# Casts on ScalarE at the end of attention, scan chunks gated as they complete, modulation and stores on GpSimd in the expert loop

## The chip, the core and the metric

The kernel runs on one core of one Trainium2 chip. Its engines run side by side and meet at semaphores: TensorE (PE, matmuls into eight PSUM banks), VectorE (DVE), ScalarE (ACT), GpSimd (POOL, no access to PSUM) and SyncE (SP, which only issues DMAs here). The core has 16 DMA engines, used by the queues of SP, ACT and POOL. The metric is device microseconds of one launch.

## What is computed

One layer of a diffusion backbone, float32, with 512 latent tokens, 256 context tokens and 1024 channels:

```python
hl = modulate(rmsnorm(xl, g_norm_mix), mod_l[0], mod_l[1])          # adaLN, mod = silu(c) @ w_ada + b_ada
u = hl @ w_in                                                        # q,k,v,o, x,B,C,z,dt, pool, merge gates
mlstm = mlstm_out(mlstm_fwd + mlstm_bwd, o, norm_g)                  # 4 heads, both directions
ssd = rmsnorm((ssd_fwd + ssd_bwd + d_skip * x) * silu(z), norm_g)    # chunked scan, state passed on
ol = (sigmoid(merge_gates) * (branches @ w_branch)).sum() @ w_out
xl = xl + mod_l[2] * ol
hl = modulate(rmsnorm(xl, g_norm_ffn), mod_l[3], mod_l[4])
y = sum over a token's 2 of 32 experts: w * (silu(h @ w_gate[e]) * (h @ w_up[e])) @ w_down[e]
out = rmsnorm(xl + mod_l[5] * y, g_final)
```

## The kernel before

Each engine has one program, written out by hand in its own block; the order on an engine is the order of the lines, and waits on semaphores tie the engines together. There is no planner.

**Matmuls in three parts.** The large projections keep float32 accuracy by splitting weights and activations into a high part (a cast to fp32r) and a low part (the rest). `tile_w3` (line 881) does one 128-column tile of a weight: 24 matmuls of 512 columns, high x high, high x low and low x high for eight blocks of K. The high part of a weight tile is cast by VectorE (`high_weights`, line 1560) into one of four slots of `w_high`, the high part of an operand by `high_operand` (line 1564, counter `op_hi`). POOL makes the low parts, `low_weights` (line 563) and `low_operand` (line 570, counter `op_lo`). Weights come in chunks of 512 columns through a ring of two; SP refills a half when TensorE has done with it (`release`). "Units" number the weight tiles: k, q, o, mg1, wb1, B, C, x, mg2, wb2, pa, mg0, wb0, wo.

**Attention** (mLSTM, four heads, two directions). TensorE computes scores (line 944) and weighted sums (`weigh`, line 957) into three banks in turn. ACT copies scores and makes exponentials (lines 1372 to 1389). VectorE multiplies them (`weights`, line 1739) and reads the sums (`outputs`, lines 1748 to 1755, counter `av_read`); a bank is free again when its sum was read. In the last head VectorE stands before `outputs(3, 0)` in a wait for the last scores and then runs eight `high_operand(h_high1, hT, m)` and four `high_weights("o", m)`. After `outputs` follow ACT's squares (1403), the norm, and on TensorE the o projection, which needs `op_lo` at 8.

**Scan** (SSD). After four intra-chunk steps TensorE runs ten state steps `n`, both directions in turn. Each has POOL's product `xw` (line 693), TensorE's chunk-state matmuls (line 1090), one row and one column of the later modulation (lines 791, 797; ACT reads them in 1442 and 1447), and from n = 4 on the matmuls from the state (line 1082, at the end 1102). VectorE multiplies those (1880), adds them to `ytok` (1885), scales the state (1899) and adds to it (1907, counter `st_ok`). At n = 6 it casts hT into `h_high2`. At the end it multiplies each of the four chunks of `ytok` with silu(z) in `zbuf` (1915, counter `yz_ok`) and after each casts one mg2 weight tile. `w_high` lies on the same memory as `zbuf`, so a slot can be written when its chunk has been gated. ACT squares the chunks (1457), VectorE normalises them (1922), and TensorE does mg2 tiles 0 to 3, the transposes of ytok (1115) and mg2 tiles 4 to 7.

**Experts.** VectorE counts the assignments and writes a table of blocks of 64 rows. A loop over 32 experts, two per turn, with an inner loop over the expert's blocks (33 in all), runs on TensorE, ACT and VectorE; SP loads 6 MB of weights per expert into two sets of three slots. Per block TensorE does gate and up (1220), half the next gather (1198), a transpose (1227), the other half and the down projection (1237). ACT copies the lower halves (1523, 1532) and the gathered rows (1511); VectorE adds (2097, 2109), multiplies (2100) and prepares the one-hot of a later block (`match_rows`, 2064; `fill_onehot`, 2071). ACT issues the store of the block's 64 rows to `y_scr` (line 1534) and waits for the landing of a store (`y_out`) before the next block's copies into `y_low`, since `y_sb` is one buffer:

```python
act.wait_ge(y_mm, blk + 1)
act.wait_ge(y_out, blk * 16 + 16)
for half in range(2):
    A(y_low[0:BS, 512 * half:512 * half + 512], bank[3 + half][BS:2 * BS, :], ACT.Copy).then_inc(y_lo, 1)
act.wait_ge(y_ok2, blk * 2 + 4)
act.dma_start(y_scr[blk], y_sb[0:BS, :]).then_inc(y_out, 16)
```

**Tail.** After the last store ACT marks `blocks_done` (1537). POOL loads the modulation row and g_final to all partitions (758, 759) and gathers each token's two rows (762, four chunks of 128 tokens). VectorE scales, adds, modulates and adds the residual per chunk (2124 to 2127), ACT makes square and root (1540, 1541), VectorE normalises (2117), POOL issues the output stores (767).

## Time and profile before

| | us |
|---|---|
| median of 3 runs | 1759.5 |
| lowest, highest | 1753.38, 1759.99 |
| the profiled execution | 1758.86 |
| its span, first to last instruction | 1757.0 |

| engine | busy us | share of the span | instructions |
|---|---|---|---|
| TensorE | 1565.6 | 89% | 9869 |
| VectorE | 861.4 | 49% | 1274 |
| ACT | 415.2 | 24% | 818 |
| POOL | 482.2 | 27% | 322 |

The profile shows one execution. Times in it are microseconds from the first instruction. A busy time counts what an engine executes, not its waits; a chain is followed back from the last instruction, at each step to what released it. The granted clock is a share of TensorE's full clock. Its mean over the kernel is 0.940.

### The profile page before, as it was taken

To read this page: it belongs to the slowest core of one execution; us is meant where nothing else is said; L and a number is where in the kernel's file an instruction comes from. 1 tells how busy PE (TensorE), PEld (TensorE's weight loads), DVE (VectorE), ACT (ScalarE), POOL (GpSimd) and SP (SyncE) were. 2 spreads that over 40 slices of the span, in tenths; PEclk is the share of its full clock that TensorE was granted. 3 is DMA by queue.
4 is the path that set the end of the run, shared out by engine and by line. 5 is a ranking of instruction groups with operands and counts; after the bars stand their busy time and mean duration, and the time that the engine had idled before them with its cause. 6 is when DMAs were issued, how large, how long until landed. Compare 5 with 4: busy or idle time off the path is not lost.

```text
span 1757.0 us, 25046 instructions
## 1 busy us (share of the span) xinstructions
PE 1565.6 (89%) x9869; PEld 1042.1 (59%) x9870; DVE 861.4 (49%) x1274; ACT 415.2 (24%) x818; POOL 482.2 (27%) x322
## 2 busy tenths in 40 slices
PE   4999998959999898888699999893999999999990
PEld 2688544748788785555578858762444444444440
DVE  2898402663436684447945863517333333333335
ACT  2432104322001123631200110025222222222221
POOL 2333201153643223333664554716000000000002
PEclk8899999979999998889889999996999999999995
DMA  9212512001221213319112412604999999999964
GB/s 324 92 48 96 144 48 84 12 1 48 96 96 48 97 49 144 135 59 333 48 48 96 168 50 97 240 29 116 377 429 428 429 429 428 429 429 429 429 253 173
DMA packets 66941, 329.95 MB, mean 188 GB/s; under 512 B 3868, under 2 KB 4236, under 8 KB 53824
## 3 DMA queue, kind: packets, MB, share of 16 engines
q1 hardware_dynamic: 58320, 292.56, 42.2%
q0 software_dynamic: 5504, 27.76, 4.6%
q10 hardware_dynamic: 3056, 8.79, 1.3%
q8 instruction: 41, 0.67, 0.2%
q14 instruction: 20, 0.16, 0.0%
HBM read 311.98 MB, written 17.13 MB: 187 GB/s over the span
## 4 chain that ended last, share of the span: by engine, by line
PE 75%; DVE 9%; DMA 9%; ACT 3%; issue 2%; POOL 1%; SPq 1%; ACTq 0%; DVEq 0%; POOLq 0%
PE bank L881 36%; PE bank L1220 9%; DMA arena<-in_w_exp_up_dram 6%; PE bank L1237 5%; PE bank L925 5%; PE bank L1198 4%; PE bank L957 3%; PE bank L1029 3%; PE bank L944 2%; DMA arena<-in_w_ada_dram 2%; PE bank L1227 1%; ACT arena L1434 1%; PE bank L1051 1%; PE bank L791 1%; PE bank L1132 1%
## 5 line engine op out<-in xcount | busy, mean ns | idle before, releaser
L563 POOL TENSOR_TENSOR ring_low<-arena,w_high 128x1024 fp32r<-128x1024 f32 x104 | 263.4, 2536 | 329.2 <-DVE w_high L1560 329.1
L1220 PE MATMUL bank<-arena 128*64 128x512 f32 x1056 | 234.0, 593 | 7.8 <-DMA arena<-in_w_exp_up_dram 6.3
L881 PE MATMUL bank<-hT_low,w_high 128*128 128x512 f32 x576 | 227.1, 394 | 0.0
L1560 DVE CAST w_high<-arena 128x1024 fp32r<-128x1024 f32 x104 | 95.7, 927 | 189.7 <-PE bank L881 138.7
L1220 PEld LDWEIGHTS bank<-arena 128*64 128x64 f32 x1056 | 75.1, 137 | 160.6 <-issue 146.6
L881 PE MATMUL bank<-h_high,w_high 128*128 128x512 f32 x384 | 152.0, 396 | 0.6 <-DVE arena L1785 0.6
L881 PE MATMUL bank<-h_high,ring_low 128*128 128x512 f32 x384 | 150.2, 391 | 0.0
L758 POOL DMA_DIRECT2D arena<-mod_scr x1 | 0.6, 566 | 498.9 <-ACT ms L1537 498.9
L1673 DVE SCALAR_TENSOR_TENSOR arena<-arena,vec 128x512 f32<-128x512 f32 (+1 forms) x156 | 133.5, 856 | 5.5
L1198 PEld LDWEIGHTS bank<-arena 128*128 128x128 bf16 x3264 | 103.3, 99 | 41.6 <-issue 41.6
L881 PEld LDWEIGHTS bank<-hT_low,w_high 128*128 128x128 f32 x576 | 110.1, 191 | 22.4 <-issue 0.2
L1198 PE MATMUL bank<-arena 128*128 128x64 bf16 x3264 | 107.8, 194 | 14.6 <-DVE arena L2071 14.6
L1237 PE MATMUL bank<-arena 128*64 128x512 f32 x528 | 120.6, 598 | 0.0
L2109 DVE TENSOR_TENSOR arena<-bank,arena 64x512 f32<-64x512 f32 x66 | 42.3, 678 | 121.6 <-ACT arena L1532 121.6
L957 PE MATMUL bank<-arena 128*128 128x257 f32 x288 | 69.2, 403 | 23.8 <-DVE arena L1753 19.2
L1313 ACT ACTIVATE arena<-bank 128x512 f32<-128x512 f32 (+1 forms) x52 | 35.7, 692 | 211.3 <-PE bank L881 211.3
L925 PE MATMUL bank<-arena 128*128 128x512 f32 x192 | 82.8, 593 | 0.0
L881 PEld LDWEIGHTS bank<-h_high,ring_low 128*128 128x128 f32 x384 | 72.6, 189 | 15.5
L881 PEld LDWEIGHTS bank<-h_high,w_high 128*128 128x128 f32 x384 | 72.7, 189 | 15.3 <-issue 0.8
L957 PEld LDWEIGHTS bank<-arena 128*128 128x128 f32 x288 | 58.1, 203 | 36.1 <-DVE arena L1753 20.4
L881 PE MATMUL bank<-br_high,w_high 128*128 128x512 f32 x192 | 74.7, 389 | 0.0
L881 PE MATMUL bank<-br_high,ring_low 128*128 128x512 f32 x192 | 74.7, 389 | 0.0
(405 smaller groups left out, 2625.4 us busy)
## 6 DMA issues: line engine op xcount, KB each, us to landing
arena<-in_w_exp_gate_dram SPq DMA_DIRECT2D x32, 2048.0 KB, 17.2
arena<-in_w_exp_up_dram SPq DMA_DIRECT2D x32, 2048.0 KB, 19.9
arena<-in_w_exp_down_dram SPq DMA_DIRECT2D x32, 2048.0 KB, 18.3
arena<-in_w_in_dram SPq DMA_DIRECT2D x22, 2048.0 KB, 7.7
arena<-in_w_ada_dram SPq DMA_DIRECT2D x12, 2048.0 KB, 9.4
arena<-in_w_branch_dram SPq DMA_DIRECT2D x6, 2048.0 KB, 8.0
y_scr<-arena ACTq DMA_DIRECT2D x33, 256.0 KB, 7.8
arena<-a_scr POOLq DMA_DIRECT2D x4, 2048.0 KB, 9.3
```

The lines of the kernel that those rows point to most:

```text
L563: g.tensor_tensor(raw_tile(u, ring_low), raw_tile(u), w_high[u % NHI].bitcast(f32), ALU.subtract).then_inc(w_lo, 1)
L881: ins = mm(bk(gi)[:, 0:n_tok], a[:, k, :], b, start=k + j == 0, stop=(k, j) == (KT - 1, 2))
L925: ins = mm(bk(gi)[:, :], tok, ring[n % NW][:, k, :], start=k == 0, stop=k == KT - 1)
L957: ins = mm(bank[(4, 6, 7)[n % 3]][:, 0:HD + 1], attn[u % 2][:, cc, P * i:P * i + P], vone[:, cc, (HD + 1) * h:(HD + 1) * (h + 1)], start=j ...
L1029: ins = mm(bk(gi)[:, :], hT[:, k, P * i:P * i + P], ring[n % NW][:, k, :], start=k == 0, stop=k == KT - 1)
L1198: ins = mm(bank[(0, 5)[half]][:, BS * (m % 4):BS * (m % 4) + BS], part[:, i, P * m:P * m + P], onehot[:, i, :], start=i + j == 0, stop=(i, ...
L1220: ins = mm(bank[1 + j][at:at + BS, :], xg[:, k, :], w[:, k, :], start=k < 2, stop=k >= KT - 2)
L1237: ins = mm(bank[3 + half][BS * odd:BS * odd + BS, :], aT[:, f + odd, :], w[:, f + odd, 512 * half:512 * half + 512], start=f == 0, stop=f ...
L1313: A(o, i_, ACT.Copy).then_inc(act_read, 1)
L1560: v.tensor_copy(w_high[u % NHI], raw_tile(u)).then_inc(w_hi, 1)
L1673: ins = v.scalar_tensor_tensor(a, src[:, j:j + w], tap(j), a, ALU.mult, ALU.add)
L2109: v.tensor_tensor(y_sb[0:BS, 512 * half:512 * half + 512], bank[3 + half][0:BS, :], y_low[0:BS, 512 * half:512 * half + 512], ALU.add).the ...
```

## The change

It has four parts. At the end of attention the eight hT casts go to ACT, behind its last exponentials, and the four o weight tiles are cast by VectorE and lowered by POOL ahead of attention. At the end of the scan ACT casts hT into `h_high2` ahead of the modulation rows; POOL lowers one tile after each xw product from n = 2; VectorE gates chunks 2, 1, 3, 0 in that order, each when complete, and ACT casts the mg2 tile whose slot that frees and then squares the chunk; TensorE does mg2 tile 0 ahead of the last state matmuls. In the expert loop POOL multiplies y_sb with the modulation row, stores it and marks `y_gone`, for which ACT waits in place of `y_out`; VectorE's `match_rows` moves behind the copy of aT. In the tail VectorE has two operations per chunk ahead of the square, the two row loads stand ahead of POOL's loop, and SP issues the output stores.

```diff
@@ -44,6 +44,7 @@
 N_MOD = 8
+Y_ORDER = (2, 1, 3, 0)
 Z_AT = ((0, 1, 2, 3), (4,), (5, 6), (7,))
@@ -319,7 +320,7 @@
         neg_acs = area(R0 + 25600, 2, NC_ALL, SH)
-        junk = area(R0 + 18500, D)
+        junk = area(R0 + 6144, D)
         br2 = area(R0, KT, T)
...
@@ -492,6 +494,10 @@
+        def hi_slot(u):
+
+            return w_high[u % NHI if u < unit_no[("mg2", 0)] else Y_ORDER[u % NHI]]
+
         def h_ready(eng, m):
@@ -548,6 +554,10 @@
                                      ).then_inc(expert_in[s], 16)
+            for i in range(NC_LAT):
+                sp.wait_ge(fin_ok, i + 1)
+                sp.dma_start(out[0][P * i:P * i + P, :], yg[2 * i]).then_inc(out_done, 16)
+            sp.wait_ge(out_done, 16 * NC_LAT)
...
@@ -629,6 +639,7 @@
             pool.wait_ge(m_out, 16)
+            low_weights("o", 0, 4)
             pool.wait_ge(gemm_done, place[("v", 11)] + 1)
@@ -644,7 +655,7 @@
             low_operand(0, hT, hT_low, h_high1)
-            low_weights("o", 0, 8)
+            low_weights("o", 4, 8)
             low_weights("mg1", 0, 4)
@@ -693,7 +704,8 @@
                                 coef[:, d, cc, :, None].to_broadcast([P, SH, SP_]), ALU.mult).then_inc(xw_ok, 1)
-            low_operand(2, hT, hT_low, h_high2)
+                if n >= 2:
+                    low_operand(2, hT, hT_low, h_high2, n - 2, n - 1)
             low_weights("mg2", 0, 8)
@@ -752,20 +764,26 @@
             pool.wait_ge(mod_out_s, 16)
-
-            pool.wait_ge(blocks_done, 1)
-            pool.wait_ge(idx_ok, 1)
+            pool.wait_ge(split_ok, 8)
             pool.dma_start(mod_out, mod_scr.partition_broadcast(P)).then_inc(mod_in_s, 16)
             pool.dma_start(g_last, g_final.partition_broadcast(P)).then_inc(mod_in_s, 16)
+            pool.wait_ge(idx_ok, 1)
+            pool.wait_ge(mod_in_s, 32)
+            pool.wait_ge(table_ok, 1)
+            n_blocks = pool.value_load(table[0:1, NE:NE + 1], min_val=NE, max_val=MAXB)
+            with pool.Fori(0, n_blocks, 1) as blk:
+                pool.wait_ge(y_ok2, blk * 2 + 4)
+                g.tensor_tensor(y_sb[0:BS, :], y_sb[0:BS, :], mod_out[0:BS, :], ALU.mult).then_inc(y_scaled, 1)
+                pool.wait_ge(y_scaled, blk * 2 + 1)
+                g.tensor_tensor(y_mark[0:BS, 0:1], mod_out[0:BS, 0:1], mod_out[0:BS, 0:1], ALU.mult).then_inc(y_scaled, 1)
+                pool.dma_start(y_scr[blk], y_sb[0:BS, :]).then_inc(y_out, 16)
+                pool.wait_ge(y_out, blk * 16 + 16)
+                g.tensor_tensor(y_mark[0:BS, 1:2], mod_out[0:BS, 0:1], mod_out[0:BS, 0:1], ALU.mult).then_inc(y_gone, 1)
             for i in range(NC_LAT):
...
                                          bounds_check=MAXB * BS - 1).then_inc(yg_in[i], 16)
-            for i in range(NC_LAT):
-                pool.wait_ge(fin_ok, i + 1)
-                pool.dma_start(out[0][P * i:P * i + P, :], yg[2 * i]).then_inc(out_done, 16)
-            pool.wait_ge(out_done, 16 * NC_LAT)
...
@@ -1103,9 +1121,10 @@
                 n_inter += 1
-
-            pe.wait_ge(op_lo, 24)
-            for m in range(4):
+                if d == 0:
+                    pe.wait_ge(op_lo, 24)
+                    tile_w3("mg2", 0, h_high2, hT_low)
+            for m in range(1, 4):
                 tile_w3("mg2", m, h_high2, hT_low)
@@ -1397,6 +1416,10 @@
+            act.wait_ge(gemm_done, place[("S", 6 * HEADS - 1)] + 1)
+            for m in range(KT):
+                A(h_high1[:, m, :], hT[:, m, :], ACT.Copy).then_inc(op_hi, 1)
+
             act.wait_ge(av_read, 32)
@@ -1447,13 +1470,18 @@
             act.wait_ge(intra_mm, NC_LAT)
+            for m in range(KT):
+                A(h_high2[m], hT[:, m, :], ACT.Copy).then_inc(op_hi, 1)
             for n in range(N_MOD + 1):
...
                     take_col(n - 1)
-            for i in range(NC_LAT):
-                act.wait_ge(yz_ok, 1 + i)
+            arrived(act, first_chunk["mg2"])
+            for n, i in enumerate(Y_ORDER):
+                u = unit_no[("mg2", n)]
+                act.wait_ge(yz_ok, n + 1)
+                A(hi_slot(u), raw_tile(u), ACT.Copy).then_inc(w_hi, 1)
                 link(A(junk, ytok[:, i, :], ACT.Square, accum_out=ms[:, i:i + 1]))
@@ -1513,7 +1541,7 @@
                 take_gathered(0, half)
-            A(ms[:, 4:8], ms[:, 4:8], ACT.Silu).then_inc(y_out, 16)
+            A(ms[:, 4:8], ms[:, 4:8], ACT.Silu).then_inc(y_gone, 1)
             with act.Fori(0, NE // 2, 1) as ep:
@@ -1527,14 +1555,9 @@
                         act.wait_ge(y_mm, blk + 1)
-                        act.wait_ge(y_out, blk * 16 + 16)
+                        act.wait_ge(y_gone, blk + 1)
                         for half in range(2):
                             A(y_low[0:BS, 512 * half:512 * half + 512], bank[3 + half][BS:2 * BS, :], ACT.Copy).then_inc(y_lo, 1)
-                        act.wait_ge(y_ok2, blk * 2 + 4)
-                        act.dma_start(y_scr[blk], y_sb[0:BS, :]).then_inc(y_out, 16)
-            n_blocks = act.value_load(table[0:1, NE:NE + 1], min_val=NE, max_val=MAXB)
-            act.wait_ge(y_out, n_blocks * 16 + 16)
-            A(ms[:, 0:4], ms[:, 0:4], ACT.Copy).then_inc(blocks_done, 1)
             for i in range(NC_LAT):
...
@@ -1755,18 +1778,14 @@
+            for m in range(4):
+                high_weights("o", m)
             dve.wait_ge(em_ok, 1)
...
                 weights(h, 1)
-                if h == HEADS - 1:
-                    dve.wait_ge(gemm_done, place[("S", 6 * HEADS - 1)] + 1)
-                    for m in range(KT):
-                        high_operand(h_high1, hT, m)
-                    for m in range(4):
-                        high_weights("o", m)
                 outputs(h, 0)
@@ -1885,12 +1904,13 @@
+            def gated(i):
+
+                dve.wait_ge(act_read, read_no[place[("z", 7)]][1])
+                v.tensor_tensor(ytok[:, i, :], ytok[:, i, :], zbuf[:, i, :], ALU.mult).then_inc(yz_ok, 1)
+
             for n in range(10):
                 d, step = n % 2, n // 2
-                if n == 6:
-                    dve.wait_ge(gemm_done, place[("z", 7)] + 1)
-                    for m in range(KT):
-                        high_operand(h_high2, hT, m)
                 cc = ([0, 1, 2, 3, 4], [1, 0, 5, 4, 3])[d][step]
@@ -1907,16 +1927,14 @@
                 dve.wait_ge(st_ok, n + 1)
+                if n >= 8:
+                    gated(Y_ORDER[n - 8])
             for d in range(2):
...
                 n_inter += 1
-            dve.wait_ge(act_read, read_no[place[("z", 7)]][1])
-            for i in range(NC_LAT):
-                v.tensor_tensor(ytok[:, i, :], ytok[:, i, :], zbuf[:, i, :], ALU.mult).then_inc(yz_ok, 1)
-
-                dve.wait_ge(yz_ok, i + 1)
-                high_weights("mg2", i)
+                gated(Y_ORDER[2 + d])
             dve.wait_ge(root, 3)
+            dve.wait_ge(yz_ok, 4)
             link(v.reciprocal(ms[:, 0:NC_LAT], ms[:, 0:NC_LAT]))
@@ -2090,9 +2108,6 @@
                     with dve.Fori(first, end, 1) as blk:
-                        dve.wait_ge(row_ok, blk + 2)
-                        dve.wait_ge(hot_ok, blk + 2)
-                        match_rows(blk + 2)
                         dve.wait_ge(gate_lo, blk + 1)
@@ -2102,6 +2117,9 @@
                         v.tensor_copy(aT.rearrange("p f s -> p (f s)"), bank[6][:, 0:DE // P * BS]).then_inc(aT_ok, 1)
+                        dve.wait_ge(row_ok, blk + 2)
+                        dve.wait_ge(hot_ok, blk + 2)
+                        match_rows(blk + 2)
                         dve.wait_ge(gather_mm, blk * 2 + 4)
@@ -2117,14 +2135,11 @@
-            dve.wait_ge(mod_in_s, 32)
             for i in range(NC_LAT):
...
                 a, b = yg[2 * i], yg[2 * i + 1]
-                link(v.tensor_scalar(a, a, wtok[0][:, i:i + 1], None, ALU.mult))
-                link(v.scalar_tensor_tensor(a, b, wtok[1][:, i:i + 1], a, ALU.mult, ALU.add))
-                link(v.tensor_tensor(a, a, mod_out, ALU.mult))
-                v.tensor_tensor(a, a, xltok[:, i, :], ALU.add).then_inc(fin_ok_pre, 1)
+                link(v.scalar_tensor_tensor(a, a, wtok[0][:, i:i + 1], xltok[:, i, :], ALU.mult, ALU.add))
+                v.scalar_tensor_tensor(a, b, wtok[1][:, i:i + 1], a, ALU.mult, ALU.add).then_inc(fin_ok_pre, 1)
                 if i:
```

## Rows read from the trace of the kernel before

**Rows 1.** The page: the chain that ended last, by engine, shares of the span

```profile
PE 75%; DVE 9%; DMA 9%; ACT 3%; issue 2%; POOL 1%; SPq 1%; ACTq 0%; DVEq 0%; POOLq 0%
```

**Rows 2.** Timeline, attention's end: start us, us, engine, line, operation, count, [idle before <-releaser]

```profile
358.28 13.16 PE L957 MATMUL bank<-arena 128*128 128x257 f32 x60
...
370.70 9.16 DVE L1564 CAST h_high<-arena 128x512 fp32r<-128x512 f32 x8
...
371.20 11.45 POOL L570 TENSOR_TENSOR hT_low<-arena,h_high 128x512 fp32r<-128x512 f32 x8 [25.89 <-DVE h_high L1564]
...
379.79 8.90 DVE L1560 CAST w_high<-arena 128x1024 fp32r<-128x1024 f32 x4
...
389.77 13.40 PE L957 MATMUL bank<-arena 128*128 128x257 f32 x48 [18.33 <-DVE arena L1753]
```

**Rows 3.** Windows: stretch, its length, busy us (x) of each engine, clock, DMA share, GB/s

```profile
389.80:403.00 13.20, 13.20 (x49) 11.15 (x49) 5.83 (x24) 0.00 (x0) 3.39 (x2) 0.79 0.00 0
```

**Rows 4.** Chain in order of time around attention's end: start us, us, what

```profile
331.84 7.81 PE bank L957 x36
...
403.17 43.55 PE bank L881 x192
```

**Rows 5.** Groups by form, whole span: count | busy us, mean ns | idle before, releasers

```profile
L563 POOL TENSOR_TENSOR ring_low<-arena,w_high 128x1024 fp32r<-128x1024 f32 x104 | 263.4, 2536 | 329.2 <-DVE w_high L1560 329.1
...
L693 POOL TENSOR_TENSOR arena<-arena,ssd_small 128x1024 f32<-128x1024 f32 x10 | 20.6, 2068 | 54.7 <-PE bank L1090 34.7 <-PE bank L1051 20.0
...
L570 POOL TENSOR_TENSOR hT_low<-arena,h_high_a 128x512 fp32r<-128x512 f32 x4 | 6.9, 1753 | 0.0
...
L1457 ACT ACTIVATE arena<-arena 128x1024 f32<-128x1024 f32 x4 | 4.2, 1059 | 25.7 <-DVE arena L1915 25.7
...
L2126 DVE TENSOR_TENSOR arena<-arena 128x1024 f32<-128x1024 f32 x4 | 4.9, 1224 | 0.1
...
L2124 DVE TENSOR_SCALAR arena<-arena 128x1024 f32<-128x1024 f32 x4 | 3.1, 776 | 12.6 <-DMA arena<-y_scr,idx 12.6
```

**Rows 6.** Timeline of POOL ahead of attention

```profile
268.99 0.57 POOL L637 DMA_DIRECT2D arena<-m_scr  x1 [53.69 <-PE bank L925]
```

**Rows 7.** Chain in order of time at the scan's end

```profile
816.18 1.30 DVE arena L1880 x2
...
818.76 2.82 DVE arena L1899
...
822.92 1.43 DVE h_high_a L1564 x4
...
853.06 3.48 PE bank L1102 x8
...
864.62 24.46 PE bank L881 x96
```

**Rows 8.** Windows, 100 us of the expert loop

```profile
1500.00:1600.00 100.00, 96.06 (x966) 45.65 (x964) 31.11 (x61) 24.26 (x46) 0.00 (x0) 1.00 1.01 428
```

**Rows 9.** Timeline, ACT and VectorE at two block ends of the expert loop

```profile
1443.95 1.08 ACT L1532 ACTIVATE arena<-bank 64x512 f32<-64x512 f32 x2 [3.29 <-PE bank L1237]
...
1444.57 1.28 DVE L2109 TENSOR_TENSOR arena<-bank,arena 64x512 f32<-64x512 f32 x2 [3.69 <-ACT arena L1532]
...
1458.22 1.08 ACT L1532 ACTIVATE arena<-bank 64x512 f32<-64x512 f32 x2 [3.29 <-PE bank L1237]
```

**Rows 10.** Line 1534, the loop's y stores on ACT's queue

```profile
L1534 ACTq DMA_DIRECT2D y_scr<-arena x33: 481/496/559, 1244.3 to 1712.3; - x33
...
DMA to landing us min/median/max: 2.9/7.8/9.1
```

**Rows 11.** Line 625, the 16 zero stores of y_scr on POOL's queue

```profile
DMA to landing us min/median/max: 2.9/9.0/14.1
```

**Rows 12.** DMA issues: tile, queue, count, KB, median us to landing

```profile
mod_scr<-ada POOLq DMA_DIRECT2D x1, 4.0 KB, 12.6
```

**Rows 13.** Timeline of POOL at the first gather

```profile
1717.42 1.11 POOL L762 DMA_INDIRECT arena<-y_scr,idx  x1 [0.30 <-issue]
```

More of the change, by code:

```diff
@@ L353, in build @@
         y_sb = area(39456, D)
+        y_mark = area(34900, 2)
         w_route = area(33280, KT, WIDE)
@@ L408, in build @@
         eq_ok, row_ok = sem("eq_ok"), sem("row_ok")
-        ada2_read, split_ok, split_hi, blocks_done = (
-            sem("ada2_read"), sem("split_ok"), sem("split_hi"), sem("blocks_done"))
+        ada2_read, split_ok, split_hi = (
+            sem("ada2_read"), sem("split_ok"), sem("split_hi"))
         xg_ok, gate_mm, up_mm, y_mm, gate_lo, up_lo, y_lo = (
@@ L415, in build @@
             sem("aT_ok"), sem("y_ok2"), sem("y_out"))
-        fin_ok_pre = sem("fin_ok_pre")
+        fin_ok_pre, y_scaled, y_gone = sem("fin_ok_pre"), sem("y_scaled"), sem("y_gone")
         mod_out_s, mod_in_s, yg_in, fin_ok = (
@@ L562, in low_weights @@
                     pool.wait_ge(w_hi, u + 1)
-                    g.tensor_tensor(raw_tile(u, ring_low), raw_tile(u), w_high[u % NHI].bitcast(f32), ALU.subtract).then_inc(w_lo, 1)
+                    g.tensor_tensor(raw_tile(u, ring_low), raw_tile(u), hi_slot(u).bitcast(f32), ALU.subtract).then_inc(w_lo, 1)
             def low_operand(n, whole, low, high, lo=0, hi=KT):
@@ L874, in tile_w3 @@
                 freed(pe, gi)
-                w_h, w_l = w_high[u % NHI], raw_tile(u, ring_low)
+                w_h, w_l = hi_slot(u), raw_tile(u, ring_low)
                 for k in range(KT):
@@ L1559, in high_weights @@
                     dve.wait_ge(gemm_done, unit_end(u - NHI))
-                v.tensor_copy(w_high[u % NHI], raw_tile(u)).then_inc(w_hi, 1)
+                v.tensor_copy(hi_slot(u), raw_tile(u)).then_inc(w_hi, 1)
             def high_operand(high, whole, m):
```

## The prediction

> **What bounds the kernel now.** I read first the chain of work that ended last, by engine: 75% of it is TensorE, 9% VectorE and 9% DMA [rows 1]. So an edit pays only where TensorE stands still, or after TensorE's last matmul. I then went along that chain in order of time, looking for the pieces that belong to another engine, and opened the timeline around each. Three places lie under this change.
>
> *End of attention.* VectorE, behind the last weights, makes eight casts of hT (9.16 us) and four of the o weights (8.90 us) before it reads the next attention outputs [rows 2]. TensorE has three accumulation banks, so it stops at 358.28 + 13.16 = 371.44 and starts again at 389.77: 18.3 us. The 48 matmuls after the gap take 13.40 us at a mean granted clock of 0.79 [rows 3], between the levels 1.2 and 2.4 GHz; 36 of the same kind took 7.81 us before it [rows 4].
>
> *End of the scan.* From about 809 us the VectorE steps are the chain, 822.92 - 816.18 = 6.74 us each. Eight casts of hT stand in one of them. After the last scan matmuls (853.06 + 3.48 = 856.54) TensorE waits for the mg2 weights until 864.62, then does four tiles in 24.46 us [rows 7].
>
> *Expert loop.* TensorE is 96% busy at full clock, and the DMA engines are full at 428 GB/s [rows 8]. One block takes 1458.22 - 1443.95 = 14.27 us where TensorE sets it [rows 9]. No edit inside this loop can gain much; it can only lose. Behind the loop come the gathers and a VectorE tail.
>
> **Part 1, attention: gain 20.5 us (18 to 21).** The twelve casts leave the gap. The eight of hT go to ACT behind its last exponentials, where it next has nothing to do until 404 us. A cast has 512 elements per row; ACT's pass over 1024 takes 1.06 us [rows 5], so about 0.6 each, faster than POOL consumes them. The four o weights are cast and lowered ahead of attention, where POOL stands idle for 53.7 us before 268.99 [rows 6]; four subtracts of 2.54 us [rows 5] fit, and VectorE waits there for the score path too. I cost both at nothing; without that cover it would be 10 us.
> VectorE then reads its outputs at 370.70 instead of 388.69; TensorE restarts 1.1 us later (389.77 - 388.69 [rows 2]), at 371.8. The 48 matmuls at the pace of rows 4 take 48 x 7.81 / 36 = 10.4 us: 382.2. The next thing that could be late is POOL's eight subtracts, which started at 371.20 and took 11.45 us with VectorE casting beside them [rows 2]: started at 370.8 they end at 382.2. So the o GEMM starts at about 382.5 instead of 403.17: 20.6, taken as 20.5. If POOL's eight take 1.75 us each, as tiles of that kind do in the scan [rows 5], they end at 384.8 and the gain is 18.4. Everything behind waits for TensorE relative to that start (weights chunks are released by its own matmuls), so it shifts whole.
>
> **Part 2, scan: gain 16.5 us (12 to 18.7).** ACT casts hT right after the last intra matmuls; it is idle there until the first adaLN row. POOL lowers one tile after each xw product. POOL's xw product takes 2.07 us [rows 5] and a tile 1.75; together 3.8 of a 6.7 us step, so the next xw is not delayed, and the state products that run beside POOL are already at their long time (2.82 [rows 7] against 1.22 for a product of that size alone [rows 5]).
> Without the casts (two groups of 1.43, overlapped: 2.7 us) the sixth step starts at 822.92, not 825.6. Three steps follow at 6.74, 6.74 and, with POOL now idle, about 5.1: the ninth state is ready at 841.5 (844.7 before). Chunk 2 is gated there; a product of this size takes 1.22 us [rows 5]: 842.7. ACT casts mg2 tile 0 (1.06): 843.9. POOL lowers it (2.54 [rows 5]): 846.5. TensorE does that tile, 24 x 43.55 / 192 = 5.44 us at full clock [rows 4] and 8.1 if it starts as the four in rows 7 did (24.46 - 3 x 5.44): 852 to 854.7. The last inter matmuls are queued behind this tile (2 to 3.5 us): 854 to 858; VectorE waits for them, and chunk 0, the last gate and the last weight tile wait for VectorE: two products of 1.3, one add, one gate, a cast, a subtract are 1.3 + 1.25 + 1.2 + 1.06 + 2.54 = 7.4 us, against two mg2 tiles of 5.44 that TensorE has meanwhile. So tiles 1 to 3 run without a gap: 16.3 us more, ending at 870.4 to 874.5, against 864.62 + 24.46 = 889.08. The middle is 872.5: 16.5. The normalisation (a square of 1.06, a root, four scalings near 1.22: about 8 us from the last gate, 860) hides under the tiles only just; if it is 3 us late that is the lower half of my range. What stays at 889 in the old order (transposes, br2) shifts whole.
>
> **Part 3, expert loop: 0 (0 to 36 lost).** The multiply, two markers and the store move to POOL, which is otherwise idle. What matters is the one buffer y_sb: the next ACT copy waits until the store has landed. The cycle is ACT copies and VectorE adds (1443.95 to 1445.85, 1.9 us [rows 9]), the multiply, two markers with their waits (about 0.5), and the landing. The multiply is bounded by 2.07 (the broadcast product) and 2.54 (the subtract) [rows 5], same width; I take 2.1, since the rows are contiguous. The store from ACT's queue lands 7.8 us after issue in the median and 9.1 at most, 2.9 with idle DMA engines [rows 10]. Not shown before: a store on POOL's queue beside full weight loads. Nearest rows: the 16 stores of the same 256 KB on POOL's queue, 2.9 to 14.1 with 9.0 in the median, but queued behind each other [rows 11]; and one strided 4 KB store beside expert loads, 12.6 [rows 12]. I take 8.3, nearest to the same bytes under the same load. Cycle: 1.9 + 2.1 + 0.5 + 8.3 = 12.8 us, below 14.27: hidden, with 1.5 us to spare. ACT's own queue has the gate copy behind that wait, and TensorE's a_tr behind the gate copy.
> The Trainium skill, "DMA: Bandwidth & Descriptors", section SWDGE vs HWDGE vs iDMA, speaks against this edit: POOL writes its descriptors into SBUF rings, which some VectorE modes lock it out of, while ACT's queue is immune. The least landing is 2.9 us on both queues [rows 10, 11], so it doesn't show there; no run here shows it beside the loop.
> The one-hot comparison (0.76 us on VectorE) moves behind aT; it stands beside matmuls before and after: 0. The mod and g_final loads move to the loop's start, where after expert 1's weights the DMA engines are idle until the first release: 0; if not, 1 MB at 428 GB/s is 2.4 us.
>
> **Part 4, tail: gain 7.5 us (5 to 9).** Added: after the last add, POOL's multiply and markers, 2.6 us, ahead of the store. Removed: ACT's marker and POOL's two load issues, from landing at 1712.3 + 2.9 = 1715.2 [rows 10] to the first gather at 1717.42 [rows 13], about 1.7 of these 2.2 us. So the first gather is issued 0.9 later. But 1 MB of loads no longer lies before the gathers, up to 2.4 us of transfer: first pair lands 0.5 us earlier (from 0.9 later to 1.5 earlier). VectorE loses per chunk one scale and one product, 0.78 + 1.22 [rows 5], four times: 8.0; about 1.0 comes back as waiting for ACT's square and root of the last chunk. Sum 8.0 - 1.0 + 0.5 = 7.5. SP's queue, idle by then, issues the stores: 0.
>
> **Sum.** 20.5 + 16.5 + 0 + 7.5 = 44.5. The profiled execution took 1758.86 (span 1757.0), 0.6 below the median 1759.5: 1714.4, told against the median as 1715.
>
> **Rivals.**
> *Store cycle too long (slower).* Place: POOL's queue in the loop. It decides once landing exceeds 14.27 - 4.5 = 9.8 us. Up to a cycle of 14.6 it costs little: that is the mean now, (1712.3 - 1244.3) / 32 [rows 10], as DMA holds part of the loop. Beyond, the loss is 33 x (cycle - 14.6). At a landing of 12.6 [rows 12] the cycle is 17.1 and the loss 82 us: 1797. For it: that row. Against: its 4-byte pieces are not our 4 KB rows. Chance 5%. The ring rule cited above would be its mechanism.
> *Store cycle partly binding.* Landing 10.3 to 11.2, cycle 14.8 to 15.7, loss 7 to 36: 1722 to 1751, the price at its middle 1736. For it: the 9.0 median of rows 11 is near. Against: the same bytes landed within 9.1 at the same load [rows 10]. 12%.
> *The scan gives its gain back.* POOL's tile delays xw, or the root comes late and TensorE waits ahead of the transposes: part 2 falls to 3 (only the removed casts of 2.7): 1728. For it: VectorE slows to 2.8 beside POOL. 8%.
> *The change doesn't do what it says* in attention: the casts sit before a wait that holds them (chunk o or POOL late), TensorE's gap stays, 20 us less: 1735. 3%.
>
> **How the numbers follow.** Forecast 72%: 1715, its own spread from the bounds 1708 to 1724. The range 1707 to 1740 takes in most of the second and third rivals. A measurement tells about 0.5% (8.8 us) from no change; faster than 1750.7 are forecast, scan, attention and nearly all of the partial case: 0.93; same 0.02; slower 0.05.
>
> **What would show it.** Right: no TensorE gap over 1 us at 371 and matmuls there near 0.217 us apart; mg2 tile 0 ahead of the last inter matmuls and the transposes some 37 us earlier; blocks still 14.27 apart where TensorE sets them; ACT's y copies released by TensorE, not by POOL's marker; two VectorE operations per chunk ahead of each square. Wrong: ACT waiting for the marker, o or mg2 matmuls released by POOL, or transposes released by the normalisation.

## Result, and the profile after the change

| | median, us | lowest to highest | runs |
|---|---|---|---|
| before | 1756.4 | 1753.3 to 1760.0 | 4 |
| changed | 1715.8 | 1713.5 to 1716.1 | 4 |

The ratio is 0.9765 (95% interval 0.9738 to 0.9792): 2.35% faster, 40.7 us between the medians. The forecast was 1715. The profiled executions have spans of 1757.0 and 1714.3 us, 42.7 apart. The total came out as forecast, but not from the terms of the forecast: one part brought less, one brought more for a reason that the prediction did not have, and the two errors have opposite signs.

The first look is again at the page: busy time by engine, and the chain that ended last by engine.

```profile
PE 1549.9 (90%) x9869; PEld 1032.3 (60%) x9870; DVE 832.3 (49%) x1246; ACT 426.5 (25%) x837; POOL 590.1 (34%) x450
...
PE 51%; issue 24%; DVE 9%; POOL 9%; DMA 4%; ACT 3%; SPq 1%; POOLq 0%; DVEq 0%; ACTq 0%
```

Of the chain, TensorE has 51% instead of 75% [rows 1], and "issue" 24%. It would be wrong to read that POOL now bounds the loop. The chain is followed back from the end, and the gathers now stand on POOL's queue right behind POOL's own loop, so the way back runs through POOL's idle time there. What a block costs is read from its period, below.

**Ahead of attention.** Timelines of VectorE and POOL at the end of the v GEMM (start us, us, engine, line, operation, count, [idle before <-releaser]):

```profile
267.97 0.36 DVE L1752 TENSOR_TENSOR ssd_small<-ssd_small 128x192 f32<-128x192 f32 x1 [44.13 <-ACT ssd_small L1383]
268.25 6.80 DVE L1583 CAST w_high<-arena 128x1024 fp32r<-128x1024 f32 x4
...
269.08 10.47 POOL L573 TENSOR_TENSOR ring_low<-arena,w_high 128x1024 fp32r<-128x1024 f32 x4 [57.00 <-DVE w_high L1583]
279.50 0.57 POOL L648 DMA_DIRECT2D arena<-m_scr  x1
```

The casts of the o weights were to lie under the idle time of [rows 6]. They don't: VectorE is idle for 44.1 us and then casts, behind an operation that waits for ACT's exponentials (line 1383, after ACT's last v copy). The kernel before had the same wait in the same place:

```profile
271.40 0.36 DVE L1729 TENSOR_TENSOR ssd_small<-ssd_small 128x192 f32<-128x192 f32 x1 [44.13 <-ACT ssd_small L1364]
```

POOL is idle for 57.0 us and subtracts afterwards, and the load of the m rows, which stood at 268.99 in [rows 6], is issued at 279.50. Attention waits for it.

**Through attention.** The chain in order of time, then the timeline where TensorE used to stand:

```profile
288.72 10.03 PE bank L975 x36
...
386.36 43.58 PE bank L899 x192
```

```profile
373.78 4.25 ACT L1421 ACTIVATE h_high<-arena 128x512 fp32r<-128x512 f32 x8
...
374.47 9.87 POOL L580 TENSOR_TENSOR hT_low<-arena,h_high 128x512 fp32r<-128x512 f32 x8 [25.35 <-ACT h_high L1421]
...
375.69 10.67 PE L975 MATMUL bank<-arena 128*128 128x257 f32 x48 [0.44 <-DVE arena L1776]
```

At the end everything is as forecast: 0.44 us of idle time for 18.33 [rows 2], 48 matmuls in 10.67 us (forecast 10.4) for 13.40, eight ACT casts in 4.25, eight POOL subtracts in 9.87 (forecast 11.4). The o GEMM starts at 386.36 for 403.17 [rows 4].
To split these 16.8 us, times are told from the first k tile, the first long stretch of TensorE. Its piece of the chain, before and after:

```profile
72.00 66.78 PE bank L881 x384
```

```profile
68.56 66.80 PE bank L899 x384
```

Nothing of the change lies ahead of it (in the other twelve profiles it starts between 68.3 and 71.0, so 3.4 us of the 42.7 are the slow start of that one execution of before). From there the first weighted sums start at 284.33 - 72.00 = 212.33 before and 288.72 - 68.56 = 220.16 after: **7.8 us lost ahead**. The o GEMM starts at 331.2 before and 317.8 after: 13.4 gained in all, so **21.2 gained at the end**.

**Scan.** The end of the intra-chunk matmuls in the chain of before, then the chain of the changed kernel from there to the last two of the first four mg2 tiles:

```profile
772.93 7.10 PE bank L1051 x32
```

```profile
755.74 7.10 PE bank L1069 x32
...
822.09 0.69 DVE arena L1927
...
825.26 3.44 DVE arena L1904
...
835.02 3.26 DVE arena L1910
...
838.36 1.07 ACT w_high L1484
...
839.50 3.49 POOL ring_low L573
...
843.04 11.19 PE bank L899 x48
```

The ninth state is ready at 822.78. From the end of the intra matmuls (780.04 before, 762.84 after) that is 59.9 us; the prediction had 841.5 - 780.04 = 61.5. The four tiles end at 854.23, 91.4 after the intra matmuls, where the forecast was 90.4 to 94.5 and before had 109.0. The first mg2 tile, forecast at 5.44 to 8.1 us, took 5.7 at a granted clock of 1.00 (827.7 to 833.4). What the prediction did not have is the price of gates beside POOL's subtracts: the third and fourth took 3.26 and 3.31 us, where it had 1.22 for each. The first two, with no subtract beside them, took 1.23.
The Trainium skill, "SBUF — State Buffer", section "Who interferes with whom", has that rule: a VectorE instruction with two SBUF inputs contends with a GpSimd instruction that reads SBUF. The trace agrees: gates and adds take 1.23 us alone and 3.3 to 3.4 where POOL's subtract had begun first. Of a subtract and an add that start together, at 833.76 and at 839.50, the add takes 1.23 and the subtract is the slow one, 3.43 and 3.48 for 2.4 alone.

**Behind the scan.** Timelines of POOL, VectorE and TensorE at the transposes of y, then the waits of the pooling stage (engine, line, waited for: us in total, times, longest):

```profile
851.54 11.10 POOL L573 TENSOR_TENSOR ring_low<-arena,w_high 128x1024 fp32r<-128x1024 f32 x4 [3.84 <-DVE w_high L1583]
...
856.15 1.80 DVE L1587 CAST br_high<-arena 128x512 fp32r<-128x512 f32 x1
...
863.62 0.71 DVE L1587 CAST br_high<-arena 128x512 fp32r<-128x512 f32 x1
...
865.14 0.77 PE L899 MATMUL bank<-h_high_a,w_high 128*128 128x512 f32 x1 [0.38 <-DVE arena L1945]
```

```profile
DVE w_high L1583 <- DMA arena<-in_w_in_dram: 9.8, 1, 9.8
...
PE bank L1151 <- DVE arena L1977: 8.3, 1, 8.3
```

POOL's subtracts of mg2 tiles 4 to 7 now stand in one block of 11.10 us beside the transposes, and VectorE's casts there take 1.80 us until POOL is done with them, then 0.71. POOL is not idle then: it subtracts br tiles of 128x512 back to back (1.4 us each), and these leave the casts at 0.71. The next tile starts 10.9 us after the fourth (854.23 to 865.14), before 9.2 (889.08 to 898.28): 1.7 lost. In the pooling stage TensorE waits 8.3 us instead of 4.0 because a chunk of weights landed 13.5 us after its issue (before 9.1).

**Loop and tail.** Three views: who released ACT's copies of y (line 1560), the landing of the y stores, the POOL multiplication; then the timeline behind the last block, of before (VectorE's last add and its last operation) and of the changed kernel.

```profile
  PE bank L1256: 102.7, 32
  POOL arena L781: 3.4, 1
```

```profile
DMA to landing us min/median/max: 2.9/7.9/9.1
```

```profile
L776 POOL TENSOR_TENSOR arena<-arena 64x1024 f32<-64x1024 f32 x33 | 77.7, 2355 | 139.4 <-DVE arena L2127 139.4
```

```profile
1710.88 1.28 DVE L2109 TENSOR_TENSOR arena<-bank,arena 64x512 f32<-64x512 f32 x2 [3.68 <-ACT arena L1532]
...
1747.51 1.28 DVE L2117 SCALAR_TENSOR_TENSOR arena<-arena,ms 128x1024 f32<-128x1024 f32 x1
```

```profile
1679.32 1.28 DVE L2127 TENSOR_TENSOR arena<-bank,arena 64x512 f32<-64x512 f32 x2 [3.60 <-ACT arena L1560]
...
1680.68 2.33 POOL L776 TENSOR_TENSOR arena<-arena 64x1024 f32<-64x1024 f32 x1 [8.06 <-DVE arena L2127]
...
1683.67 0.57 POOL L779 DMA_DIRECT2D y_scr<-arena  x1 [0.40 <-issue]
...
1686.67 0.19 POOL L781 TENSOR_TENSOR arena<-arena 64x1 f32<-64x1 f32 x1 [2.43 <-DMA y_scr<-arena]
...
1687.66 1.12 POOL L784 DMA_INDIRECT arena<-y_scr,idx  x1 [0.80 <-issue]
...
1694.84 1.28 DVE L2141 SCALAR_TENSOR_TENSOR arena<-arena 128x1024 f32<-128x1024 f32 x1 [14.24 <-DMA arena<-y_scr,idx]
...
1709.92 1.29 DVE L2135 SCALAR_TENSOR_TENSOR arena<-arena,ms 128x1024 f32<-128x1024 f32 x1
```

In 32 of 33 blocks TensorE releases ACT's copy; POOL's marker does it once. The landing on POOL's queue is 7.9 us in the median and 9.1 at most, against 7.8 and 9.1 on ACT's [rows 10]. From the first gather matmul to the last copy of y the loop takes 487.2 us, before 488.4.
The tail, from the end of the last add of a block to the end of the span, takes 1714.3 - 1680.6 = 33.7 us, before 1757.0 - 1712.2 = 44.8: 11.1 gained. In three stretches: up to VectorE's first operation behind the loop 14.2 (before 12.6), from there to the end of its last 16.4 (24.0), and behind it **3.1 (8.2)**.

The 42.7 us between the two profiles, stage by stage (gained, or lost with a minus): start 3.4, attention 13.4, scan 18.0, transposes and pooling -1.7 and -3.0, routing 0.3, loop 1.2, tail 11.1; together 42.7.

### The profile page after: what moved, and what is told of

Read it like the earlier page. It is cut to its first block, busy times and chain, and to the rows that moved or that the text cites. A ratio compares the mean times of both kernels' runs of the same rounds, so it can differ in the third digit from the quotient of the medians.

```text
span 1714.3 us, 25265 instructions
## 1 busy us (share of the span) xinstructions
PE 1549.9 (90%) x9869; PEld 1032.3 (60%) x9870; DVE 832.3 (49%) x1246; ACT 426.5 (25%) x837; POOL 590.1 (34%) x450
## 4 chain that ended last, share of the span: by engine, by line
PE 51%; issue 24%; DVE 9%; POOL 9%; DMA 4%; ACT 3%; SPq 1%; POOLq 0%; DVEq 0%; ACTq 0%
PE bank L899 33%; PE bank L943 5%; POOL arena L776 5%; PE bank L975 3%; PE bank L1047 3%; DMA arena<-in_w_ada_dram 2%; PE bank L962 2%; DVE arena L1972 1%; ACT arena L1457 1%; POOL y_scr L779 1%; PE bank L1069 1%; POOL ring_low L573 1%; DMA arena<-in_w_in_dram 1%; SPq L525 1%; PE bank L809 1%
## 5 line engine op out<-in xcount | busy, mean ns | idle before, releaser
L1583 DVE CAST w_high<-arena 128x1024 fp32r<-128x1024 f32 x100 | 88.1, 889 | 187.9 <-PE bank L899 127.1
L776 POOL TENSOR_TENSOR arena<-arena 64x1024 f32<-64x1024 f32 x33 | 77.7, 2355 | 139.4 <-DVE arena L2127 139.4
L1217 PE MATMUL bank<-arena 128*128 128x64 bf16 x3264 | 108.8, 195 | 14.6 <-DVE arena L2089 14.6
L781 POOL TENSOR_TENSOR arena<-arena 64x1 f32<-64x1 f32 x33 | 6.1, 185 | 234.4 <-DMA y_scr<-arena 234.4
L2115 DVE TENSOR_TENSOR arena<-bank,arena 128x512 f32<-128x512 f32 x33 | 35.4, 1073 | 83.5 <-PE bank L1239 83.5
```

The lines of the kernel that those rows point to most:

```text
L776: g.tensor_tensor(y_sb[0:BS, :], y_sb[0:BS, :], mod_out[0:BS, :], ALU.mult).then_inc(y_scaled, 1)
L1217: ins = mm(bank[(0, 5)[half]][:, BS * (m % 4):BS * (m % 4) + BS], part[:, i, P * m:P * m + P], onehot[:, i, :], start=i + j == 0, stop=(i, ...
L1583: v.tensor_copy(hi_slot(u), raw_tile(u)).then_inc(w_hi, 1)
```

## Experiments

Every ratio is to the kernel before, run beside it on the same chip. A difference told against the changed kernel is that to its median of 1715.8 us, mostly from another chip; the medians of the kernel before lie between 1754.5 and 1759.8 from chip to chip, so 2 or 3 us of such a difference mean nothing. The stages are compared in the traces, from milestone to milestone.

**o_early.** Are the casts late only because of what they stand behind?

```diff
+            for m in range(4):
+                high_weights("o", m)
             dve.wait_ge(ssd_exp, 3)
             v.tensor_tensor(coef[:, :, :, :], coef[:, :, :, :], dt[:, :, :, :], ALU.mult).then_inc(coef_ok, 1)
...
-            for m in range(4):
-                high_weights("o", m)
             dve.wait_ge(em_ok, 1)
```

> The changed kernel with one edit: VectorE's four casts of the first o weights stand ahead of its wait for ACT's exponentials of the state-space part, not behind it. Theory A (the cover that the prediction counted on was absent because the casts stood behind that wait; in the changed kernel they ran at 268.25, POOL's four subtracts to 279.5, and the mrow loads after them): the casts run at about 231 us, when the o chunk has landed, POOL is done by about 242, the first mrow load is issued at 265.5 as the v GEMM ends, and the first attention matmul moves from 288.72 to about 281; 7.8 us faster, 1708 against 1715.8. Rival A2 (attention's start is set by something else, such as ACT's score copies, or the room comes back as a wait at its end): under 3 us, 1713 to 1716.

1706.8 us (1705.0 to 1707.7), ratio to before 0.9718 (0.9686 to 0.9751); 9.0 below the changed kernel. Timelines of VectorE and POOL, and the chain:

```profile
234.04 6.80 DVE L1583 CAST w_high<-arena 128x1024 fp32r<-128x1024 f32 x4 [8.17 <-DMA arena<-in_w_in_dram]
...
234.88 10.46 POOL L573 TENSOR_TENSOR ring_low<-arena,w_high 128x1024 fp32r<-128x1024 f32 x4 [20.86 <-DVE w_high L1583]
267.34 0.57 POOL L648 DMA_DIRECT2D arena<-m_scr  x1 [22.00 <-PE bank L943]
```

```profile
282.93 9.47 PE bank L975 x36
...
380.01 43.58 PE bank L899 x192
```

The casts now wait for the chunk's landing alone, POOL is done 22 us before it is needed, and the load of the m rows follows the v GEMM. The first weighted sums start 282.93 - 70.61 = 212.3 us after the first k tile, exactly as before the change. Theory A stands: the same eight instructions cost 7.8 us where they stood and nothing 36 us earlier.

**attn_back.** What the attention part is worth in all. Its edit is the reverse of the part: VectorE casts hT and the first o weights in the last head, ACT's casts and POOL's four early subtracts go.

> The changed kernel with the attention part alone undone (hT cast by VectorE, all o weights at the end of attention). Theory A: that part brought 21.2 us at attention's end and cost 7.8 ahead of it, so undoing it costs 13.4 us: about 1729. The prediction's own step (20.5) would say 1736. A theory in which the gap at the end is covered by other work would say under 8.

1727.3 us (1722.9 to 1728.8), ratio 0.9831 (0.9794 to 0.9867); 11.6 slower than the changed kernel. From the chain, the o GEMM:

```profile
400.29 43.55 PE bank L898 x192
```

From the first k tile the o GEMM starts at 400.29 - 68.95 = 331.3, as before, for 317.8: 13.5 us. The trace gives theory A's figure and not the prediction's 20.5.

**scan_back.** The scan part alone undone (hT cast by VectorE in the seventh step, gates and mg2 casts by VectorE behind the last state, all four mg2 tiles behind the last matmuls from the state).

> The changed kernel with the scan part alone undone. Theory B (the part brings 17.7 us up to the end of the first four mg2 tiles; 1.7 are lost again in the transposes after them because POOL's subtracts of mg2 tiles 4 to 7 are bunched there beside VectorE's casts; 3.0 more were lost in the pooling stage to one weights chunk that landed 13.5 us after its issue instead of 9.1, which is chance and not the change): undoing it costs 16.0 us, about 1732, and the chunk's landing has nothing to do with it. Rival B2 (the chunk's late landing follows from the earlier scan): undoing it costs 13 us, about 1729, and the chunk lands in 9 us. The prediction (16.5, whole) says 1732.

1728.6 us (1727.3 to 1730.8), ratio 0.9845 (0.9812 to 0.9878); 12.9 slower than the changed kernel. The chain:

```profile
839.11 8.08 issue
847.19 23.67 PE bank L898 x96
```

The old wait of 8.08 us is back. From the start of the o GEMM to the end of the fourth mg2 tile it takes 870.86 - 387.75 = 483.1 us, with the part 854.23 - 386.36 = 467.9: the part brings **15.2**. The profile of before had 485.9; of its further 2.8, 1.5 are one adaLN row (16 matmuls of line 791 in 3.44 us at a granted clock of 0.55, for 1.92 at 1.00 here) and 0.8 the four mg2 tiles (24.46 for 23.67), which no edit touched. From the end of the fourth mg2 tile to the start of the mg0 GEMM scan_back takes 1012.28 - 870.86 = 141.4 us and the changed kernel 1000.80 - 854.23 = 146.6. In attn_back, out_pool and o_early, which have the scan part, it is 143.1, 142.9 and 142.6, and there the chunk landed 8.8 to 9.3 us after its issue; in long_cycle, after_again and pool_last 142.3, 142.8 and 142.6, with landings of 8.1 to 9.3. So 0.9 to 1.7 us are lost with the part, 1.3 in the mean, and some 4 belong to that landing and not to the change. Theory B had expected 16.0 and missed: the part is worth 15.2 less 1.3. The 13 us of rival B2 are met, but not its reason, since six profiles with the scan part have the short landing.

**both_early.** An attempt to win these 1.7 us of the transposes back: two of VectorE's four mg2 casts ahead of its wait for the root, on top of o_early.

```diff
+            dve.wait_ge(w_hi, unit_no[("mg2", 3)] + 1)
+            for m in range(4, 6):
+                high_weights("mg2", m)
             dve.wait_ge(root, 3)
```

> Two edits on the changed kernel: the first o weights cast ahead of the ssd_exp wait (as in o_early), and VectorE's casts of mg2 tiles 4 and 5 moved ahead of its wait for the root, so that POOL's subtracts of them start about 3.5 us earlier. Theory D (in the changed kernel the transposes of y lose 1.7 us because POOL's bunched mg2 subtracts, until 862.6, slow VectorE's br2 casts from 0.7-0.9 to 1.8 us each): the wb2 GEMM starts 1 to 2 us earlier relative to the end of the fourth mg2 tile (10.9 us after it in the changed kernel); whole kernel about 1705.5, against 1706.8 for o_early. Rival D2 (the casts delay the root or the scalings): the transposes start late and the gap stays or grows, 1707 to 1709.

1709.6 us (1707.4 to 1712.3), ratio 0.9722 (0.9702 to 0.9743), expected 1705.5: no gain over o_early. The timeline of VectorE:

```profile
839.14 3.50 DVE L1583 CAST w_high<-arena 128x1024 fp32r<-128x1024 f32 x2 [1.19 <-ACT w_high L1484]
...
842.76 6.81 DVE L1943 TENSOR_SCALAR arena<-arena,ms 128x1024 f32<-128x1024 f32 x4
```

POOL starts earlier, but now the four scalings run beside it and take 6.81 us for 2.74, and the two casts 3.50 for 1.3. The next tile starts 11.2 us after the fourth (the stage alone is compared, as the late chunk, 15.4 us here, is in this profile too). Theory D missed: the cost of POOL beside VectorE was moved, not removed. The rival that the scalings suffer stands.

**long_cycle.** How much room does the store cycle have?

```diff
-                pool.wait_ge(y_scaled, blk * 2 + 1)
+                pool.wait_ge(y_scaled, blk * 3 + 1)
+                g.tensor_tensor(y_sb[0:BS, :].rearrange("p (b f) -> p b f", b=8), y_sb[0:BS, :].rearrange("p (b f) -> p b f", b=8),
+                                ones[0:BS, None, :].to_broadcast([BS, 8, P]), ALU.mult).then_inc(y_scaled, 1)
+                pool.wait_ge(y_scaled, blk * 3 + 2)
```

> The changed kernel with one more POOL multiplication of y_sb (by ones) in each block between the copy of y and its store. It measures how much room the store cycle has. My count from the changed kernel's trace: ACT copy to VectorE's last add 1.9, multiply 2.3, marker and issue 1.1, landing 7.9 less the 0.6 of issue it includes, marker 0.3: about 13.1 against a block of 14.27. With 2.4 more it is 15.5, over the loop's mean of 14.6: 33 x 0.9 = 30 us slower, about 1745, and ACT's y copies are released by POOL's marker in most blocks. Rival E2 (the landing falls when the store comes later in the block, or the chain has more room than counted): under 8 us, below 1724.

1749.2 us (1748.9 to 1756.8), ratio 0.9968 (0.9946 to 0.9990); 33.4 slower, expected 30. Who released ACT's copies of y:

```profile
  POOL arena L784: 186.2, 29
  PE bank L1259: 12.8, 4
```

29 of 33 are now released by POOL's marker. One more operation of 2.4 us takes back four fifths of what the whole change brings. The cycle shows in the stores, whose issues run from 1218.3 to 1717.3: 15.6 us from one to the next, for 14.6 in the changed kernel. Less the added 2.4 that is about 13.2 in the changed kernel: of the cover of 1.5 us that the prediction relied on, 1.1 is there (14.27 - 13.2).

**match_old.** The one-hot comparison back at the head of the block.

> The changed kernel with the one-hot comparison back at the head of the block. The loop of the changed kernel ran 1.2 us shorter over 33 blocks. Prediction's step: 0. Theory F (the comparison ahead of the gate sum delays it by 0.8 us in blocks where its wait is late): 1 to 3 us slower; if the ACT store was the cause of the 1.2 us, no change.

1714.8 us (1712.1 to 1718.6), ratio 0.9751 (0.9733 to 0.9768): no change. From the first gate matmul to the last copy of y it takes 481.4 us, for 480.8 in the changed kernel and 482.6 before. So at most 0.6 us is the comparison's: theory F's 1 to 3 us do not show, and the prediction's 0 stands within what the times can tell.

**tail_dve.** POOL stores y without multiplying; VectorE does four operations per chunk behind the gathers, as before.

> The changed kernel with the modulation multiplied by VectorE behind the loop again (four operations per chunk there), POOL only storing y in the loop. By the trace: the last store goes 2.8 us earlier (no multiply and marker), VectorE has 7.7 us more behind the first gather: 5 us slower, about 1721. A rival in which the gathers, not VectorE, set the tail: no change or up to 2.8 us faster.

1721.5 us (1719.1 to 1723.4), ratio 0.9792 (0.9773 to 0.9811); 5.7 slower, expected 5. The multiply's place is worth what VectorE's operations cost, less the 2.8 us by which the multiply makes the last store later.

**out_pool.** Where do the 5.1 us behind VectorE's last operation come from?

```diff
-            for i in range(NC_LAT):
-                sp.wait_ge(fin_ok, i + 1)
-                sp.dma_start(out[0][P * i:P * i + P, :], yg[2 * i]).then_inc(out_done, 16)
-            sp.wait_ge(out_done, 16 * NC_LAT)
...
+            for i in range(NC_LAT):
+                pool.wait_ge(fin_ok, i + 1)
+                pool.dma_start(out[0][P * i:P * i + P, :], yg[2 * i]).then_inc(out_done, 16)
+            pool.wait_ge(out_done, 16 * NC_LAT)
```

> The changed kernel with the four output stores issued by POOL again and not by SP. Theory C (the tail gained 11.1 us and not 7.5 because the last store ends 3.1 us after VectorE's last operation on SP's queue and 8.2 us on POOL's): 5 us slower, about 1721, with the end 8.2 us after VectorE's last operation. The prediction's step (0 for the queue): no change, the difference is in the gathers.

1722.3 us (1721.1 to 1726.1), ratio 0.9811 (0.9777 to 0.9846); 6.5 slower, expected 5. The last store and the landings of the four stores:

```profile
core 0 of [0], span 1719.8 us
...
1709.21 0.53 POOL L785 DMA_DIRECT2D out_dram<-arena  x1 [1.10 <-DVE arena L2135]
```

```profile
DMA to landing us min/median/max: 2.9/2.9/3.0
```

The time is there, but the transfer isn't it. The last store lands at about 1709.2 + 2.9 = 1712.1, and the span goes on for 7.7 us; on SP's queue the landing is 2.6. VectorE ended at 1708.9, so 10.9 us lie behind it, where theory C had 8.2. That raised the next question.

**pool_last.** Is it the queue of the stores, or POOL being the last engine to end? SP issues the stores; POOL's program gets one wait more at its end.

```diff
+            pool.wait_ge(out_done, 16 * NC_LAT)
```

> The changed kernel with one wait added at the end of POOL's program: for the four output stores, which SP still issues. In out_pool the last store on POOL's queue had landed 2.9 us after its issue, at about 1712.1, yet the span ended at 1719.8. Theory H (the 7.7 us behind the landing are POOL's own end of program, whenever it is the last engine to end): the span ends about 8 to 11 us after VectorE's last operation, 5 to 7 us slower, 1721 to 1723. Rival H2 (they come with stores on POOL's queue, however POOL ends): the span ends 3.1 us after VectorE's last operation, no change, 1716.

1720.7 us (1719.3 to 1726.9), ratio 0.9811 (0.9786 to 0.9835); 4.9 slower, with not one transfer moved. VectorE's last operation and the span:

```profile
core 0 of [0], span 1717.6 us
...
1706.24 1.28 DVE L2136 SCALAR_TENSOR_TENSOR arena<-arena,ms 128x1024 f32<-128x1024 f32 x1
```

1717.6 - 1707.5 = 10.1 us behind VectorE, for 3.1. The last store was issued at 1707.6 and landed 2.6 us later, so 7.4 us follow the landing that POOL waits for. Theory H stands: POOL takes some 7 us to end in these two runs, and where it ends last they are on the path.

**after_again, x_late, o_x_late.** The changed kernel again; with the 2 MB load of x moved out of the pooling stage; and that together with o_early.

```diff
             pool.wait_ge(gemm_done, place[("yT", 7)] + 1)
-            pool.dma_start(xl, x_scr.rearrange("p (k t) -> p k t", k=KT)).then_inc(xl_in, 16)
...
+            pool.dma_start(xl, x_scr.rearrange("p (k t) -> p k t", k=KT)).then_inc(xl_in, 16)
             low_weights("mg0", 4, 8)
```

> The changed kernel itself, unaltered, beside the next two. Expected 1715.8 again (1713.5 to 1716.1 seen). In the profile: the weights chunk whose load is issued at about 933 us lands either after 9 us, as in four of the runs so far, or after 13.5 to 15.4, as in four others; the time follows it by about 4 us.

> The changed kernel with the 2 MB load of x (POOL's queue, from x_scr) moved from the start of the pooling stage to the middle of the mg0 weights, where no chunk is awaited; it is needed only at wo. Theory G (that chunk of weights lands late because it shares the DMA engines with the load of x issued 3.2 us behind it; 404 GB/s flow in these 10 us; VectorE's pooling waits for the chunk and TensorE for the pooling): the chunk lands in 7 to 8 us in every run, TensorE's wait for the pooled tiles falls from 8.3 us to 2 to 3: 4 to 6 us faster than the changed kernel beside it, and less spread. Rival G2 (the landing depends on the chip or on the read itself, not on the load beside it): no change.

> Both edits that helped or should: the first o weights cast ahead of the ssd_exp wait, and the load of x moved. If the gains add (they lie in different stages, 400 us apart, each followed by a stretch that TensorE sets): 7.8 and 4 to 6, so 1702 to 1705. If something between absorbs the first, no better than 1706.8.

| | median, us | lowest to highest | ratio to before (95%) |
|---|---|---|---|
| after_again | 1717.0 | 1711.5 to 1717.2 | 0.9760 (0.9732 to 0.9788) |
| x_late | 1713.1 | 1712.4 to 1715.9 | 0.9745 (0.9717 to 0.9773) |
| o_x_late | 1705.8 | 1702.8 to 1707.3 | 0.9697 (0.9669 to 0.9726) |

The waits for that chunk, in after_again and then in o_x_late:

```profile
DVE w_high L1583 <- DMA arena<-in_w_in_dram: 9.1, 2, 5.5
```

```profile
DVE w_high L1583 <- DMA arena<-in_w_in_dram: 8.9, 2, 5.2
```

The unaltered kernel shows the short landing this time (9.25 us), in its quickest run. With the load of x gone the chunk took 7.7 us in x_late and 9.0 in o_x_late, where theory G wanted 7 to 8 in every run: beside the short landings of 8.1 to 9.5, about 1 us is all that the load of x can be seen to cost. Whether it is what makes 9 into 14 can't be told from two profiles: the long landing was seen in four of the twelve profiles that had the load of x there, and in neither of the two without. Three of those four (both_early, match_old, tail_dve) ran on one chip, which gave 8.1 in long_cycle. The 3.8 us between after_again and x_late lie inside the spread of both, so theory G's 4 to 6 us are not shown. o_x_late is 7.4 below x_late: the early casts again, now on another chip. Its 1705.8 misses the expected 1702 to 1705, which had counted on both gains.
o_early and o_x_late are quicker than the changed kernel by 9 and 10 to 11 us; between the two there is no difference that these runs can tell.

## Why the prediction was right in its total, and where it was wrong

*Part 1, attention (forecast 20.5, measured 13.4).* The end went nearly as worked out, 21.2 us. The step that failed is "I cost both at nothing", for the o weights: it took an engine's idle time for room that the casts could use. VectorE's idle time was a wait, and the change puts the casts behind it. The failed term is the cover of the four o tiles, 0 forecast, 7.8 measured (o_early gives it back whole). The prediction named the price "without that cover" as 10 us and did not weigh it as a case; its rival of casts before "a wait that holds them" is priced by TensorE's gap at attention's end, which did go. The profile of before held the answer: the engine's wait and its releaser, read against the line where the casts stand in the diff.

*Part 2, scan (16.5 forecast, 15.2 by scan_back).* Right in mechanism, and near in size. Two sizes inside were off and worked against each other: two gates at 3.3 for 1.2 us, and a ninth state 1.6 us earlier. "What stays at 889 in the old order shifts whole" failed by 0.9 to 1.7 us: POOL's subtracts, which TensorE's tiles had spread before, stand in one block beside VectorE's casts of br2.

*Part 3, loop (0 forecast, +1.2 measured).* Right: the block stays at 14.27 where TensorE sets it, and the landing, taken as 8.3, is 7.9. The multiply took 2.36 for 2.1. long_cycle shows that the store cycle can bind as the rivals say, with about 1 us of room to that point: 2.4 us more cost 33. Of the Trainium skill, "DMA: Bandwidth & Descriptors", section "SWDGE vs HWDGE vs iDMA", the prediction weighed the rule that some VectorE modes can keep POOL from writing the descriptors of its DMAs. The trace does not show such a delay here: 7.9 and 9.1 us against 7.8 and 9.1.

*Part 4, tail (7.5 forecast, 11.1 measured).* VectorE's stretch shrank by 7.6 (7.0 forecast). The first pair did not come 0.5 us earlier but 1.6 later: from the last add to the first gather it is 7.1 us for 5.3 before (1.8 more, where 0.9 was forecast), and the pair lands 7.2 us behind that, for 7.4; the loads of mod and g_final had cost the gathers 0.2 us and not up to 2.4. The step that failed most is "SP's queue issues the stores: 0". It was worth 5.1 between the two profiles (8.2 to 3.1), through the end of POOL's program.

*The sum.* Forecast 44.5; measured, without what belongs to the two executions, 13.4 + 15.2 - 1.3 + 1.2 + 11.1 = 39.6, and 40.7 between the medians. The forecast started from 1759.5, the median of the first three runs of before, which is 3.1 above the median of the four. Against the sum of the stages the gain was put 4.9 too high (7.1 in attention, 1.3 in each of the scan and what follows it, less 3.6 in the tail and 1.2 in the loop), and the base 3.1 too high. That 1715 was met to within 1 us is in part luck: the errors of the parts cancel in part, and the base shifts by nearly what remains.

## What to carry to other kernels

Work moved into an engine's idle time is hidden only if it stands ahead of the wait that makes the time idle: look up the releaser of the idle time and compare its line with the place of the new instructions. In this kernel it paid to give the last stores to an engine other than POOL, and to let POOL end early. When a cycle is hidden by a small margin, measure the margin by adding a known operation, before anything else is put into it.

## What the runs showed of the hardware that was not expected

- POOL needs 5 to 8 us to end. With it the last engine, 8.2 (before), 10.9 (out_pool) and 10.1 us (pool_last) lie between VectorE's last operation and the end of the span, of which 5.0, 7.7 and 7.4 follow the landing of the last store; with POOL's last instruction some 16 us ahead of the end, 3.1 and 0.5. No instruction in the trace fills that time. What it is stays open, and so does why it is shorter in the kernel before.
- Beside POOL's subtracts of 128x1024 VectorE's operations between SBUF tiles can take two to four times as long: a product 3.3 for 1.23 us, a cast of 128x1024 about 1.7 (both_early) or 2.7 to 2.8 (before) for 0.7, four scalings 6.81 for 2.74. Beside its subtracts of 128x512 at the same place the casts kept their 0.71. Moving one of them out of POOL's way brought the next one into it (both_early).
- A 2 MB chunk with the same load behind it, 3.2 us later, landed after 8.1 to 9.5 us in eight profiles and after 13.5 to 15.4 in four. It moves the stage behind it by 4 us, a tenth of what the change brings, and its cause is open.
